# The first norm of a hybrid decoder layer: order of ScalarE's table load and of the first loads, and added TensorE work

**Trace summary.** How to read it: one execution, slowest core, us unless ns; L and a number is a source line. 1 busy time by engine, 2 the same in 40 slices (tenths; PEclk the granted TensorE clock), 3 DMA queues, 4 the chain that set the end, 5 groups by cost and what they waited for, 6 DMA issues and landing times.

```text
span 763.0 us, 10853 instructions
## 1 busy us (share of the span) xinstructions
PE 669.1 (88%) x4214; PEld 491.1 (64%) x4214; DVE 334.5 (44%) x620; ACT 282.1 (37%) x513; POOL 190.6 (25%) x162
## 2 busy tenths in 40 slices
PE   4999999998999999999999996689999999944440
PEld 3688888887887798888777886555345445522210
DVE  4349897989776422365469334710000000000008
ACT  7322656473264643663554032122122222210023
POOL 2044442432151151334354000212221212100010
PEclk9999999999999999999999998599999999987675
DMA  8904333040030030023951057999999999999936
GB/s 234 347 35 165 111 111 110 2 151 16 15 138 15 1 112 2 19 93 111 412 173 57 9 212 294 381 396 400 401 399 398 420 415 406 419 421 420 396 137 280
DMA packets 44418, 164.65 MB, mean 216 GB/s; under 512 B 8588, under 2 KB 12700, under 8 KB 31566
## 3 DMA queue, kind: packets, MB, share of 16 engines
q1 hardware_dynamic: 39966, 155.52, 52.9%
q0 software_dynamic: 4400, 8.42, 3.0%
HBM read 152.51 MB, written 17.96 MB: 223 GB/s over the span
## 4 chain that ended last, share of the span: by engine, by line
PE 75%; DMA 9%; DVE 6%; ACT 4%; issue 2%; POOL 1%; SPq 1%; DVEq 0%; POOLq 0%; ACTq 0%
PE bank L503 13%; PE bank L505 13%; PE bank L504 13%; PE bank L1007 8%; PE bank L1002 5%; PE bank L1044 4%; DMA arena<-in_w_expert_up_dram 4%; DMA arena<-in_w_expert_down_dram 4%; PE bank L1035 2%; PE bank L631 2%; PE bank L978 2%; DVE arena L2452 1%; PE bank L1017 1%; PE bank L894 1%; PE bank L662 1%
## 5 line engine op out<-in xcount | busy, mean ns | idle before, releaser
L1313 POOL TENSOR_TENSOR w_lo<-arena,w_hi 128x1024 fp32r<-128x1024 f32 x36 | 86.0, 2394 | 210.9 <-ACT w_hi L1475 210.9
L503 PE MATMUL bank<-h_hi,w_hi 128*128 128x512 f32 x320 | 128.2, 401 | 0.4 <-DVE arena L2024 0.4
L505 PE MATMUL bank<-h_hi,w_lo 128*128 128x512 f32 x320 | 124.9, 390 | 0.0
L504 PE MATMUL bank<-h_lo,w_hi 128*128 128x512 f32 x320 | 124.6, 389 | 0.0
L1007 PE MATMUL bank<-arena 128*64 128x256 f32 (+1 forms) x896 | 89.8, 426 | 31.8 <-DMA arena<-in_w_expert_up_dram 31.0
L1007 PEld LDWEIGHTS bank<-arena 128*64 128x64 f32 (+1 forms) x896 | 51.5, 138 | 62.0 <-issue 39.7
L2402 DVE TENSOR_TENSOR arena<-arena,bank 64x256 f32<-64x256 f32 x22 | 9.1, 413 | 171.3 <-ACT arena L1826 171.3
L1936 DVE SCALAR_TENSOR_TENSOR bank<-arena,bank 128x512 f32<-128x512 f32 x116 | 78.7, 749 | 0.1
L503 PEld LDWEIGHTS bank<-h_hi,w_hi 128*128 128x128 f32 x320 | 60.1, 188 | 13.0 <-DVE arena L2024 0.6
L505 PEld LDWEIGHTS bank<-h_hi,w_lo 128*128 128x128 f32 x320 | 60.0, 188 | 13.0
L504 PEld LDWEIGHTS bank<-h_lo,w_hi 128*128 128x128 f32 x320 | 60.2, 188 | 11.6
(11 more groups left out here) (366 smaller groups left out, 1076.9 us busy)
## 6 DMA issues: line engine op xcount, KB each, us to landing
arena<-in_w_expert_down_dram SPq DMA_DIRECT2D x33, 1024.0 KB, 21.5
arena<-in_w_expert_gate_dram SPq DMA_DIRECT2D x33, 1024.0 KB, 14.9
arena<-in_w_expert_up_dram SPq DMA_DIRECT2D x33, 1024.0 KB, 19.5
arena<-in_w_in_dram SPq DMA_DIRECT2D x8, 2048.0 KB, 8.1
arena<-in_x_dram SPq DMA_DIRECT2D x8, 512.0 KB, 7.6
arena<-in_w_in_dram SPq DMA_DIRECT2D x4, 1024.0 KB, 10.4
y_rows<-arena SPq DMA_DIRECT2D x8, 512.0 KB, 10.6
arena<-in_w_out_dram SPq DMA_DIRECT2D x2, 2048.0 KB, 10.6
```

The source lines that it names most:

```text
L503: pe.matmul(o, wh, xh, start=first, stop=False)
L504: pe.matmul(o, wh, xl, start=False, stop=False)
L505: return pe.matmul(o, wl, xh, start=False, stop=last)
L1313: gp.tensor_tensor(as_raw(w_lo[pslot(s)], s), raw(s), as_raw(w_hi[pslot(s)], s).bitcast(F32), ALU.subtract)\
```

**Old kernel.**

| | before |
|---|---|
| median of 3 runs | 763.68 us (763.5 to 767.66) |
| the profiled execution, its own time | 764.77 us |
| its span in the profile | 763.0 us |
| mean granted clock of TensorE | 0.946 of full speed |
| busy: PE / PEld / DVE / ACT / POOL | 669.1 / 491.1 / 334.5 / 282.1 / 190.6 us |
| chain that ended last | PE 75%, DMA 9%, DVE 6%, ACT 4% |

**Reference program.**

```python
for l in range(DEPTH):                      # DEPTH = 1, SEQ = 512, D_MODEL = 1024
    h = rms_norm(x, norm_mix_gain[l])
    x = x + hybrid_mixer(h, w_in[l], ...)   # z = h @ w_in; conv branch, gated delta rule, gates; y @ w_out
    h = rms_norm(x, norm_ffn_gain[l])
    x = x + hierarchical_moe(h, ...)        # 32 experts, 4 groups, top 2
return rms_norm(x, final_norm_gain)
```

**Change tried.** ScalarE runs a root on one column of constants ahead of the first square. TensorE multiplies ones with the identity, into a bank that nothing else uses yet: 16 times ahead of the transposes, once ahead of each of the eight banks, 6 times ahead of abT. SyncE issues g1, with a semaphore of its own, and the first chunk of weights right behind x; the other small loads come behind it, and the second chunk behind these. Nothing of the computed result is changed.

```diff
             wait(pe, "consts", 2)
 
+            def busy(n):
+
+                for _ in range(n):
+                    pe.matmul(bank[dw_bank[1]][:, 0:P], ones, ident, start=True, stop=True)
+
             held.extend(dw_bank)
+            busy(16)
             for k in range(KT):
                 b = begin(("hT", k), ("h_lo", k + 1))
+                busy(1)
                 for c in range(NT):
...
             b = begin("abT", ("h_hi", KT + 2))
+            busy(6)
             wait(pe, "h_lo", KT)
             wait(pe, "h_lo", KT + 1)
...
                 sp.dma_start(xs[:, c, :], xv[c]).then_inc(S[f"ld_x{c}"], 16)
-            sp.dma_start(g1, a["norm_mix_gain"][0].rearrange("(p k) -> p k", k=KT)).then_inc(S["ld_small"], 16)
-            for dst, name in ((alog, "gdn_a_log"), (dtb, "gdn_dt_bias")):
-                sp.dma_start(dst, a[name][0].partition_broadcast(P)).then_inc(S["ld_small"], 16)
-            for r in range(2):
-                sp.dma_start(gng[DK * r:DK * r + DK, :], a["gdn_norm_gain"].rearrange("o d -> d o")).then_inc(S["ld_small"], 16)
-            sp.dma_start(wab, win[:, :, C_AB:C_AB + 2 * H]).then_inc(S["ld_small"], 16)
-
+            sp.dma_start(g1, a["norm_mix_gain"][0].rearrange("(p k) -> p k", k=KT)).then_inc(S["ld_gain1"], 16)
             def load(n):
...
+            load(0)
+            for dst, name in ((alog, "gdn_a_log"), (dtb, "gdn_dt_bias")):
+                sp.dma_start(dst, a[name][0].partition_broadcast(P)).then_inc(S["ld_small"], 16)
+            for r in range(2):
+                sp.dma_start(gng[DK * r:DK * r + DK, :], a["gdn_norm_gain"].rearrange("o d -> d o")).then_inc(S["ld_small"], 16)
+            sp.dma_start(wab, win[:, :, C_AB:C_AB + 2 * H]).then_inc(S["ld_small"], 16)
+
             sp.dma_start(dwstage[0:TAPS, :], a["conv_dw_w"][0]).then_inc(S["ld_stage"], 16)
...
             sp.dma_start(gcstage[0:ST, :], a["gdn_conv_w"][0]).then_inc(S["ld_stage"], 16)
-            load(0)
             load(1)
...
+            act.wait_ge(S["eps_ready"], 1)
+            act.activation(sm["mx"][:, 0:1], epsb, ACT.Sqrt)
             for c in range(NT):
                 act.wait_ge(S[f"ld_x{c}"], 16)
                 act.activation(at(R_QK + c * D, D), xs[:, c, :], ACT.Square,
                                accum_out=sm["ss1"][:, c:c + 1]).then_inc(S["ss"], 1)
                 act.wait_ge(S["ss"], c + 1)
-                if c == 0:
-                    act.wait_ge(S["eps_ready"], 1)
                 act.activation(sm["ss1"][:, c:c + 1], sm["ss1"][:, c:c + 1], ACT.Sqrt, scale=1.0 / D,
                                bias=epsb).then_inc(S["norms"], 1)
-            act.wait_ge(S["ld_small"], 96)
+            act.wait_ge(S["ld_gain1"], 16)
```

More of the change, by code:

```diff
@@ L1475, in hi_part @@
                 act.activation(as_raw(w_hi[pslot(s)], s), raw(s), ACT.Copy).then_inc(S["w_hi"], 1)
-            act.wait_ge(S["ld_small"], 96)
+            act.wait_ge(S["ld_small"], 80)
             act.activation(ab_hi, wab, ACT.Copy).then_inc(S["h_hi"], 1)
@@ L1903, in _ @@
                 TS(xs[:, c, :], xs[:, c, :], sm["r1"][:, c:c + 1], None, ALU.mult).then_inc(S["xs_ready"], 1)
-            v.wait_ge(S["ld_small"], 96)
+            v.wait_ge(S["ld_gain1"], 16)
             for k in range(KT):
@@ L1910, in _ @@
             v.wait_ge(S["h_hi"], KT + 1)
+            v.wait_ge(S["ld_small"], 80)
             TT(ab_lo, wab, ab_hi.bitcast(F32), ALU.subtract).then_inc(S["h_lo"], 1)
```

**Estimate beforehand.** The prediction took one chain through the first 27 us, up to abT, as the bound, with TensorE busy behind it. Table load 1.28 plus abT 1.2 us gave 2.5, less 0.3: net 2.2, 761.5 us, range 759.6 to 763.8.

**After the run.** New time over old: 1.0091, so slower.

The kernel with the change takes 772.78 us, the median of 7 runs (770.7 to 774.61); the kernel before takes 765.9 us in the same comparison (7 runs, 762.33 to 767.66). The ratio is 1.0091 with a 95% interval of 1.0068 to 1.0114: 6.9 us slower, where 2.2 us faster was forecast. The profiled execution took 774.43 us, its span is 772.7 us.

What follows compares the result with a forecast made beforehand.

Steps and rivals of the forecast that it cites:

- 0.3 us back: Before abT: small parameters issued 5.2 us later, landing near 17 us, and six added matmuls may delay abT, costing 0.3 us.
- The six added matmuls ahead of abT: On TensorE just before abT: about 1.3 us of matmuls, filling waiting gaps, counted within the 0.3 us given back.
- The strongest way to the other side: Small parameters land near 21 us behind weights, abT starts 2.7 us late, about 765 us; slower by over 1%: 0.03.
- The early table load: Between ScalarE's first square and first root: the second table load, moved to while x arrives, leaves the chain, saving 1.28 us.
- The gain in abT: abT's 8 matmuls, 21.6 to 24.4 us: full instead of half clock saves 1.0 us, 1.2 with the low clock's edges.
- the head's shift would survive the expert phase: Expert phase, weights at 378 GB/s: its stream starts when earlier work frees buffers, so the net 2.2 us should shift along.

**Why the prediction was wrong.**

The change made the kernel 6.9 us slower (ratio 1.0091 [1.0068, 1.0114]). The main cause is the order of the loads: the small loads that TensorE needs for the transposes of the convolutions' parameters (par) were moved behind 2 MB of weights, the first chunk. TensorE takes its work in the program's order: par, then the small product abT, then the first chunk's product. In the trace of the changed kernel the last of these loads was issued at 16.51 us instead of 9.52, and they had landed at 21.54; TensorE stood 4.95 us in front of par, and abT started 5.9 us late. With the old order put back alone, all the rest kept, the kernel took 766.09 us against 767.14 of the kernel before; the new order by itself, without any of the rest, cost 3.4 us; and with the new order kept, but par moved behind abT, the loss was gone (767.27 us against 766.19, ratio 1.0006 [0.999, 1.0023]).

- The step that failed: the prediction counted the moved loads as "0.3 us back". It let the last one go out 5.2 us later and land near 17 us. It was issued 7.0 us later, as the queue's own rows show: the two halves of the weights took 5.86 us to issue (5.2 were taken), and the first small load behind them another 3.46 instead of 0.45, while the other small loads together took 1.9 us less than before. And it took 5.03 us to land, where about 2 us were taken from no row. The DMA view of the kernel before had rows for small loads near that number (operation, count, KB, us from issue to landing):

```profile
arena<-in_w_in_dram SPq DMA_DIRECT2D x1, 64.0 KB, 4.8
...
arena<-in_norm_mix_gain_dram SPq DMA_DIRECT2D x1, 4.0 KB, 5.8
arena<-in_gdn_a_log_dram SPq DMA_DIRECT2D x1, 4.0 KB, 5.6
```

  4.8 to 5.8 us for loads of 4 to 64 KB. (They are a guide and no more: in the changed kernel the four small loads issued between 12.5 and 14.3 us took 3.1 to 3.4 us.) Issued at 15 us and landing 5 us after, the load would have been put at 20 us; with par (1.26 us before) and the six added matmuls (1.3 us) behind it abT starts 2.3 us late, and with the 1.2 us that abT was to gain the forecast would have been about 1.1 us slower. Even a landing at 17 us gives more than 0.3 us: 17, 1.26 and 1.3 are 19.56 us, 0.6 us behind the 18.96 us that the earlier table load alone would have given.
- The six added matmuls ahead of abT were put at 1.3 us, mostly in time that TensorE spends waiting. Behind the late load they were on the path and took 2.9 us, as the granted clock had fallen to 0.50 while TensorE stood idle. Without these six alone the kernel was 2.6 us slower than before, and the trace's loss at the first chunk's end was 3.11 us instead of 5.13.
- The strongest way to the other side was named rightly, a landing near 21 us with TensorE in front of it, but priced at 2.7 us and 765 us. By the prediction's own sizes par and the six matmuls behind a landing at 21 us already give 23.56 us, 3.3 us late. It also left out the half clock behind the wait: the two took 4.48 us (21.67 to 26.15), and abT was 5.9 us late.
- The early table load, put at 1.28 us, was mis-sized. It did leave the chain, but the fourth tile of x was scaled only 0.35 us sooner (11.65 against 12.00 us). ScalarE now waited for x instead, 0.76 us in front of the third tile, whose square could start only 0.37 us sooner (7.83 against 8.20 us). In the five other kernels that had the early load the fourth tile was scaled 0.30 to 1.02 us sooner than before. Removing a delay on ScalarE gained no more than the arrival of x allowed.
- The gain in abT, put at 1.2 us for full clock, is real where TensorE had no long idle time ahead: with par moved behind abT, abT took 5.65 us until the next work started (18.42 to 24.07), where the timeline of before has 7.12 us (20.24 to 27.36). In the changed kernel about half of it was left: abT ran from 26.15 to 32.52 us, 6.37 us, as its first matmuls still had the half clock behind the long wait.
- That the head's shift would survive the expert phase held for the loss: it was 5.13 us at 38 us, 7.20 at 500 us, 9.7 at the end of the traces, and 6.9 in the medians. For a gain it was not shown: with par behind abT the head was 1.98 us ahead, and from 214 us on 0.3 us or less of it was left.
- That the ratio stayed within 1% of 1, to which a chance of 0.95 was given, is no merit of the working: it came out on the other side.

Of the other 2.0 us, between 182 and 243 us, 1.7 are the clock again. In the kernel before (first fence) TensorE waits 2.07 us for VectorE near 184 us and goes on at full clock; in the changed kernel (second fence) the same wait, 5.1 us later, is followed by a low clock (columns: us, PE, PEld, DVE, ACT, POOL busy with counts, granted clock, DMA share, GB/s):

```profile
184.00:188.00 4.00, 2.07 (x10) 1.87 (x11) 3.90 (x8) 1.50 (x2) 2.36 (x1) 1.00 0.17 66
188.00:192.00 4.00, 4.00 (x20) 3.35 (x19) 3.66 (x11) 0.00 (x0) 0.00 (x0) 1.00 0.00 0
```

```profile
189.10:193.10 4.00, 2.05 (x6) 1.75 (x7) 3.90 (x8) 1.54 (x2) 2.35 (x1) 0.81 0.17 66
193.10:197.10 4.00, 4.00 (x15) 3.26 (x15) 3.66 (x11) 0.00 (x0) 0.00 (x0) 0.76 0.00 0
```

The 16 matmuls behind the wait took 3.69 us before and 5.37 us after (191.05 to 196.42). Two of the six other kernels lost the same 1.7 us there, one with the old order of loads and one with par behind abT; where the wait was filled with matmuls, and in three kernels whose wait was left as it is, it was not lost. The remaining 0.36 us arise by 220 us in the traces of all seven kernels with any part of the change, and why is open. The last 2.5 us of the traces are not the change's alone either: in the traces of the six other kernels, the last 16 matmuls took 2.47 to 3.54 us behind a wait of 2.04 to 2.62 us for their weights, against 1.93 us behind 1.92 us in the one trace of the kernel before. That the change brings any of this about in every execution was not shown: there is one trace of each kernel, and the run times of one kernel alone differ by 2 to 5 us. So of the 6.9 us, 5.1 are explained by the late load and what stood behind it. The rest stays open; the traces show only where the clock fell in the executions that were traced.

**What to carry to other kernels.**

When loads are reordered, follow each one that is moved back to the first in-order instruction that needs it, and price it as issue time of what now stands ahead (from the queue's own rows) plus its landing time (from the DMA view), even if it is only 24 KB; an engine that takes work in program order turns one late small load into a wait of everything behind it. Filler work for the clock is free only while the engine would have waited anyway; behind a late load it is on the path, and at the low clock. A head start of 1 to 2 us in a kernel of 765 us can be lost at the next gap where the clock may fall, so it has to be followed through the trace to the end before it is counted.

**What the runs showed of the hardware.**

The granted clock does not tell TensorE's pace at the start. Before and after, the stretch of the transposes reads 1.00 (windows, first of the kernel before, then of the one after):

```profile
12.00:18.20 6.20, 6.14 (x29) 6.04 (x29) 4.33 (x7) 4.63 (x7) 0.00 (x0) 1.00 1.09 302
```

```profile
12.00:18.20 6.20, 4.72 (x43) 4.53 (x42) 5.18 (x8) 6.01 (x10) 0.00 (x0) 1.00 0.70 158
```

Yet the transposes of 128 by 128 went at one in 0.21 us before (29 in 6.26 us, from idle) and one in 0.11 us after (four transposes and two records of an added matmul in 0.66 us), with 16 added matmuls ahead of them. With the old order of the loads put back and the added matmuls kept, the pace of 0.21 us stands beside a granted clock of 0.50:

```profile
12.40:14.40 2.00, 2.00 (x12) 2.00 (x11) 0.80 (x2) 1.31 (x2) 0.00 (x0) 0.50 1.07 285
```

The timelines, before and after:

```profile
12.06 6.26 PE L486 MATMUL bank<-arena 128*128 128x128 f32 x29 [0.89 <-DVE arena L1903]
```

```profile
12.15 0.60 PE L493 MATMUL bank<-arena 128*128 128x128 f32 x4
...
12.59 0.39 PE L483 MATMUL bank<-arena 128*128 128x128 f32 x2
...
12.81 0.60 PE L493 MATMUL bank<-arena 128*128 128x128 f32 x4
```

So the added matmuls brought the faster pace in this trace: VectorE's eight h_lo steps, which follow the transposes, took 5.36 us in place of 6.44. The Trainium skill, page "TensorE: Matmul & The Clock Gate", section "What's actually happening", has the array at half rate by default until activity releases it, and its section "Seeing it yourself" warns not to trust the clock's records fully; the traces agree with both: the transposes ran at 0.21 us from idle before and at 0.11 us behind the added matmuls after, and the 0.21 us stands at a recorded 1.00.

The clock also falls at different places in executions of the same instructions: two kernels with par behind abT, whose instructions are the same up to 180 us, had it at 1.00 from 10 to 20 us in one and at 0.56 to 0.58 from 12 to 16 us in the other, and their first chunks ended 1.98 and 0.50 us sooner than that of the kernel before.
